# Dilated attention of a two-block transformer: joined maxima handed over earlier, and the last modulation sums moved into the experts' entrance

## The diff under test

`maxima(p + 1)` is issued in the unit before, right behind the `dilated_row_step` that completes its inputs, and so ahead of that unit's modulation products; `dilated_shift` stays where it was. In half 1 the sums of chunks 9 to 11 (TensorE) are taken in the entrance of `moe(0)`, in place of three 512-column matmuls of `keep_warm`; VectorE adds their biases and forms the modulation factors (`mods`) there behind `low(2)`. Half 0 keeps its sums where they were.

```diff
--- before.py
+++ after.py
@@ -1085,6 +1085,10 @@
                 from_pe()
                 link(ts(GT, bank(7, 0, 32), 0.5))
                 low(2)
+                if i == 0:
+                    for n in range(3):
+                        columns_of("ada2", 1, 9 + n, bank(6, 256 + 8 * n, 264 + 8 * n))
+                    mods("ada2", 1)
 
                 def gated(place, n):
 
@@ -1179,10 +1183,11 @@
                 for u in range(12):
                     p, g = u // 3, u % 3
                     if g == 2 and p < 3:
-                        maxima(p + 1)
                         dilated_shift(p + 1, 5 - p % 2)
                     if u + 4 < 12:
                         dilated_row_step(u + 4)
+                    if g == 1 and p < 3:
+                        maxima(p + 1)
                     next(ops, None)
                     if g == 0 and p > 0:
                         finals(4 * half + p - 1, bank(4 + (p - 1) % 2))
@@ -1205,9 +1210,10 @@
                     pair_low(7)
                 for _ in ops:
                     pass
-                dve.wait_ge(S("ada_cols"), c.at("ada") + 3)
-                for n, ch in enumerate(chunks):
-                    columns_of("ada2", 1, ch, bank(6, 8 * n, 8 * n + 8))
+                if half == 0:
+                    dve.wait_ge(S("ada_cols"), c.at("ada") + 3)
+                    for n, ch in enumerate(chunks):
+                        columns_of("ada2", 1, ch, bank(6, 8 * n, 8 * n + 8))
 
             def first_inverted(t):
 
@@ -1263,7 +1269,6 @@
             for half in range(2):
                 qkv("awin", dilated_chunks(half), 9 * half, range(6 * half, 6 * half + 3))
                 dilated_attention(half)
-            mods("ada2", 1)
             shift_logits()
             out_proj(LAT, lambda t: 0, first_inverted)
             moe(0)
@@ -1395,7 +1400,10 @@
                                  start=(r == 0), stop=(r == 1))
                 ins.then_inc(S("logits_T"), 1)
                 mm(bank(2, 0, 128), ones, tri[0], start=True, stop=True)
-                keep_warm(1, 6)
+                if i == 0:
+                    ada(1, bank(6, 256, 264))
+                else:
+                    keep_warm(1, 6)
                 pe.wait_ge(S("logits_sb"), i + 1)
                 for t in range(2):
                     ins = mm(bank(1, 32 * t, 32 * t + 20), R[:, R_LOGITS + 128 * t:R_LOGITS + 128 * t + 128],
@@ -1409,7 +1417,11 @@
                         ins = mm(o, a, hot[t], start=(n == 0), stop=(n + 1 == len(terms)))
                 ins.then_inc(S("p2d"), 1)
                 gate_rows([M2[:, i, 40:48]])
-                keep_warm(2, 6)
+                if i == 0:
+                    for n in range(1, 3):
+                        ada(1, bank(6, 256 + 8 * n, 264 + 8 * n))
+                else:
+                    keep_warm(2, 6)
 
                 from_dve()
                 pe.wait_ge(S("xs_lo"), 2 * i + 2)
@@ -1654,8 +1666,9 @@
                     if u + 4 < 12:
                         rows_of(u + 4)
                 values_of(11)
-                for n in range(3):
-                    ada(1, bank(6, 8 * n, 8 * n + 8))
+                if half == 0:
+                    for n in range(3):
+                        ada(1, bank(6, 8 * n, 8 * n + 8))
 
             def forget_attention():
                 def rows_of(p):
```

## The program it belongs to

```python
ada_in = jax.nn.silu(c)
for i in range(DEPTH):
    mod = (ada_in @ w_ada[i] + b_ada[i]).reshape(b, 6, d)
    sh_m, sc_m, g_m = mod[:, 0, None, :], mod[:, 1, None, :], mod[:, 2, None, :]
    sh_f, sc_f, g_f = mod[:, 3, None, :], mod[:, 4, None, :], mod[:, 5, None, :]
    hm = rmsnorm(x, norm_mix[i]) * (1 + sc_m) + sh_m
    ...                       # i == 0: dilated_mixer, i == 1: forgetting_mixer
    x = x + g_m * y
    hf = rmsnorm(x, norm_ffn[i]) * (1 + sc_f) + sh_f
    x = x + g_f * hierarchical_moe(hf, ...)

# in dilated_group_attention, for each of the 3 dilations
logits = jnp.einsum('znqhd,znkhd->znhqk', qs, kc) + bias
m = jnp.max(logits, axis=-1, keepdims=True)
p = jnp.exp(logits - m)
denom = jnp.sum(p, axis=-1)
out = jnp.einsum('znhqk,znkhd->znqhd', p, vc) / denom
lse = m[..., 0] + jnp.log(denom)
# in dilated_mixer: the three dilations are merged by softmax(lse)
```

## The kernel as it stood

| | |
|---|---|
| median of 3 runs | 1589.39 us (1582.44 to 1594.59) |
| the profiled execution's own time | 1589.57 us |
| its span in the profile | 1587.8 us |
| mean granted TensorE clock | 0.973 |
| PE busy | 1496.2 us (94%) |
| DVE busy | 1012.9 us (64%) |
| ACT busy | 696.9 us (44%) |
| the chain that ended last | PE 80%, DVE 11%, ACT 5%, DMA 2% |

### One profiled run, no edit

The page is one execution under the profiler, slowest core; times in us unless marked ns, Lnnn a source line. Parts: engine busy times, 40 slices in busy tenths (PEclk is TensorE's granted clock), DMA queues, the critical chain, the costliest instruction groups (busy, mean ns, idle before and its releaser), DMA issues.

```text
span 1587.8 us, 19711 instructions
## 1 busy us (share of the span) xinstructions
PE 1496.2 (94%) x7627; PEld 1099.4 (69%) x7627; DVE 1012.9 (64%) x1587; ACT 696.9 (44%) x1125; POOL 191.9 (12%) x208
## 2 busy tenths in 40 slices
PE   5999997999999899999999998999999998899999
PEld 1877772654655454887688876778887876778886
DVE  1429757743475774776667757678776656377776
ACT  3311238312211633554146523356665656456663
POOL 1558621000000202000210010000000005000000
PEclk9999999999999999999999989899999999989999
DMA  9575512102565335565676643098885430088882
GB/s 339 191 250 215 209 54 80 56 1 106 180 244 211 115 112 146 197 249 196 150 222 226 225 143 104 1 321 302 300 294 189 160 132 1 1 282 305 294 311 106
DMA packets 186474, 286.55 MB, mean 180 GB/s; under 512 B 13739, under 2 KB 95115, under 8 KB 186380
## 3 DMA queue, kind: packets, MB, share of 16 engines
q1 hardware_dynamic: 172080, 273.56, 50.0%
q0 software_dynamic: 13200, 8.84, 3.0%
q10 hardware_dynamic: 1100, 2.89, 0.5%
HBM read 283.77 MB, written 1.49 MB: 180 GB/s over the span
## 4 chain that ended last, share of the span: by engine, by line
PE 80%; DVE 11%; ACT 5%; DMA 2%; issue 1%; SPq 0%; DVEq 0%; ACTq 0%
PE ps L1304 40%; PE ps L2840 9%; PE ps L2731 3%; PE ps L2858 3%; PE ps L2860 3%; PE ps L2859 3%; DVE acc L2184 2%; DMA ring<-in_w_ada 2%; ACT ps L2032 2%; PE ps L2764 1%; PE ps L1620 1%; PE ps L2743 1%; DVE small L2397 1%; DVE P L2139 1%; PE ps L2929 1%
## 5 line engine op out<-in xcount | busy, mean ns | idle before, releaser
L1304 PE MATMUL ps<-WB,YP 128*128 128x512 f32 x1196 | 289.6, 396 | 2.7 <-DVE WB L2139 2.7
L1304 PEld LDWEIGHTS ps<-WB,YP 128*128 128x128 f32 x1196 | 228.1, 192 | 51.2 <-issue 2.2
L2139 DVE TENSOR_TENSOR WP<-ring,WP 128x2048 fp32r<-128x2048 f32 (+1 forms) x102 | 219.2, 2164 | 49.0 <-ACT WP L797 48.8
L1304 PE MATMUL ps<-WP,XP 128*128 128x512 f32 x960 | 234.8, 398 | 7.1 <-DVE WP L2139 7.1
L1304 PEld LDWEIGHTS ps<-WP,XP 128*128 128x128 f32 x960 | 179.9, 190 | 46.4 <-DVE XP L2139 5.8
L797 ACT ACTIVATE WP<-ring 128x2048 fp32r<-128x2048 f32 x94 | 179.6, 1915 | 38.1 <-PE ps L1304 38.1
L2139 DVE TENSOR_TENSOR WB<-ring,WB 128x512 fp32r<-128x512 f32 x192 | 128.0, 690 | 85.0 <-ACT WB L651 83.2
L2840 PE MATMUL ps<-ring,XT 128*128 128x512 f32 (+3 forms) x448 | 159.7, 511 | 3.0 <-ACT XT L1975 3.0
L651 ACT ACTIVATE WB<-ring 128x512 fp32r<-128x512 f32 x192 | 114.3, 629 | 53.8 <-PE ps L1304 53.8
L2840 PEld LDWEIGHTS ps<-ring,XT 128*128 128x128 f32 x448 | 81.7, 190 | 72.1 <-issue 63.6
L2184 DVE SCALAR_TENSOR_TENSOR acc<-ring,silu_c,acc 128x512 f32<-128x512 f32 x168 | 127.0, 756 | 4.4
(11 more groups left out here) (406 smaller groups left out, 2238.0 us busy)
## 6 DMA issues: line engine op xcount, KB each, us to landing
ring<-in_w_ada SPq DMA_DIRECT2D x72, 1024.0 KB, 7.4
ring<-in_a_w_in SPq DMA_DIRECT2D x36, 1024.0 KB, 5.0
ring<-in_w_gate SPq DMA_DIRECT2D x64, 512.0 KB, 4.0
ring<-in_w_up SPq DMA_DIRECT2D x64, 512.0 KB, 5.1
ring<-in_w_down SPq DMA_DIRECT2D x32, 1024.0 KB, 6.0
ring<-in_w_in SPq DMA_DIRECT2D x24, 1024.0 KB, 9.5
ring<-in_b_w_in SPq DMA_DIRECT2D x12, 1024.0 KB, 5.0
ring<-in_w_out SPq DMA_DIRECT2D x8, 1024.0 KB, 5.1
```

What stands on the lines that cost most here:

```text
L1304: ins = mm(dst, x(a), w(b), start=(start and n == 0), stop=(stop_ and n == 2))
L2139: return v.tensor_tensor(out_, a, b, op)
```

## Timing with the edit

The edit saved 1.0% of the run time.

| | before | after |
|---|---|---|
| median | 1589.18 us (1581.9 to 1597.9, 20 runs) | 1575.65 us (1563.99 to 1591.96, 20 runs) |
| ratio of the times | | 0.9898, 95% interval 0.9875 to 0.992 |
| span of the profiled execution | 1587.8 us | 1565.6 us |
| PE busy | 1496.2 us (94%) | 1481.6 us (95%) |
| DVE busy | 1012.9 us (64%) | 1010.9 us (65%) |

As a share of 1589.18 us it is 16.2 us less (12.7 to 19.9).

A forecast was written before the change was run, and what follows sets the result against it. TensorE and VectorE handing work back and forth were taken as the bound: 3 (half 0) + 5 (half 1) + 2.5 (projection) = 10.5 us off 1589.4, about 1579; predicted 1579.5 us, range 1570 to 1588.

The forecast's parts named there:

- Step 1, the waits on the path: Handovers to each new pair of heads: TensorE's waits for the joined maxima go, 3 us in half 0, 5 in half 1.
- The discount for VectorE's own chain: Handovers: gain counted a little under the waits of 3.2 and 5.7 us, as VectorE's work is the chain late in half 1.
- Step 2, the clock: Half 1: fewer gaps possibly grant a better clock, some gain lost to VectorE; no separate size, forecast set at 1579.5 us.
- Step 3, the earlier start of the projection: Output projection: starts behind the split of its eighth weight block, not the last two products and the sums; 2.5 us.
- Step 4, the entrance as neutral: Experts' entrance: unused matmuls of 2.54 us give way to two chunks' sums, 2.1 us; nothing gained, TensorE waits for VectorE anyway.
- the strongest way to a slower kernel: Entrance and first experts: one-column sums lower the clock, VectorE operations delay the first expert; over 12 us, 1592; slower 0.04.
- The rival that the clock alone did it: Both halves: filling TensorE's waits keeps the clock at 1.00 and saves 6 to 13 us with late maxima; no chance given.
- The rival that the delay was slack: Six handovers: delay mostly slack, gain from a luckier clock; later maxima stay within 3 us of before; no chance given.

The follow-up runs named there:

- the second trace of before: The kernel before, unchanged, traced once more for a second look at its clock and waits: 1591.41 us in a single execution.

## Review

### Why the prediction came out inside its range, with a sum that was a third too small

**The main cause.** The kernel got faster because the joined maxima of each new pair of heads are handed to TensorE two modulation products earlier. With this part alone the kernel took 1577.25 us against 1590.35 us, 13.7 us less by the ratio of 0.9914 (0.9882 to 0.9946). With the moved sums alone it took 1589.22 us, 1.9 us less, at 0.9988 (0.9962 to 1.0013). The whole change gave 15.1 us on the same chip and 16.2 us over 20 runs; 1575.65 us was measured where 1579.5 us had been forecast. The chance of 0.86 was put on a change within 1%; the ratio of 0.9898 lies just beyond 1%, with an interval (0.9875 to 0.992) on both sides of it, so that the runs do not settle that question.

**Step 1, the waits on the path: right.** The prediction read TensorE's waits for the joined maxima, 3.2 us in half 0 and 5.7 in half 1, as time on the path, and gave 3 + 5 us for it. After the change no such wait is left. The delay without the clock shows where the maxima were left late and unused matmuls filled TensorE's waits: half 0 took 62.32 us at a clock of 0.99, and with early maxima 59.11 us at 1.00, 3.2 us less. In half 1 early maxima saved 7.0 us (68.23 to 61.26 us with the sums in their old place, 65.80 to 58.84 us with them moved); 3.0 of it is the clock behind the handovers (worked out under step 2), 3.9 the handovers themselves. So 7.1 us instead of 8. The discount for VectorE's own chain was the right thought, and a little too small: TensorE's wait for the shift that VectorE computes next grew from 0.8 to 2.6 us in half 1.

**Step 2, the clock: named, and left out of the sum. This is the term that failed.** The prediction spoke of "a better clock" as a possibility and set it against losses to VectorE. It is regular. In all three traces in which the maxima came late and TensorE waited idle, the clock was low behind the last handover of half 0 and the last two of half 1 (in one of them 0.64, 0.81 and 0.63 over 4 us each); the waits there were 1.3, 1.6 and 2.8 us. In the one trace with the waits filled by matmuls it stayed at 1.00 behind all three of half 1. Behind the last two handovers of half 1 the same 8 row-score matmuls took 1.58 us instead of 0.85, and the 16 of the values 1.58 or 1.91 instead of 1.02. Behind the second handover of half 1 the surplus is (1.58 - 1.02) + (1.58 - 0.85) + (1.10 - 0.82) = 1.6 us, and behind the third (1.03 - 0.60) + (1.91 - 1.02) + (1.06 - 0.92) = 1.5 us: 3.0 us. In half 0 it is what is left of 63.56 - 59.11 = 4.4 us, 1.2 us. Together 4.3 us. The busy times say nearly the same: with early maxima TensorE's busy time for the same matmuls was 1.6 us shorter in half 0 (59.53 to 57.95) and 3.1 in half 1 (61.27 to 58.19, and 58.35 to 55.26 with the sums moved), 4.6 us in all; the other 6.8 us are idle time. With early maxima two traces of three kept 0.99 or 1.00 through both halves; in the third the clock fell behind the last wait for the shift in half 1, at a price of 2.4 us (61.27 against 58.84 us). So the 4.3 us are what is saved when the clock holds.

The Trainium skill's page "TensorE: Matmul & The Clock Gate" names in its section "Part 1: The HAM clock gate" two states of the array's clock, 1.2 and 2.4 GHz. The trace agrees: 4 us slices show 0.50, 1.00, or a mix of them, and the group of 8 takes 0.85 us, 1.58 us, or something between where the clock changes within it. The same page, under "A second HAM failure mode: psum-queue depth-cycling", tells of a kernel in which short idle times between groups of matmuls made the clock go up and down. What is seen here agrees in kind: the low stretches that recur lie behind waits of 1.3, 1.6 and 2.8 us.

**Step 3, the earlier start of the projection: right.** 2.5 us were forecast and 2.42 us measured: at a clock of 1.00 half 1 took 61.26 us with the sums in their old place and 58.84 with them moved. But the projection behind it also got shorter, from 29.80 to 28.33 us, since its clock was 0.94 with the sums of three chunks just ahead of it and 1.00 without. That is 1.5 us more, again by the clock. That the sums cause it is not shown: in the trace with filled waits they stood ahead of the projection too, and it took 28.18 us at 1.00.

**Step 4, the entrance as neutral: right.** With the unused matmuls it took 39.74 and 39.76 us, and 40.23, 39.59 and 39.14 us with the sums in their place. The fear behind the strongest way to a slower kernel, that the sums would keep the clock down there and the five VectorE operations would delay the first expert, came true in part: in the kernel after 10 us of the entrance ran at 0.50, and the sums of two chunks took 3.21 us there where the prediction had counted 2.1. The stretch as a whole changed by no more than 0.6 us either way, because the first 24 matmuls of the experts then ran at full speed, 5.69 us instead of 7.31. That too is not shown to be the sums' doing: with the unused matmuls in place and the waits in the halves filled those 24 took 5.71 us.

**The sum again.** Waits 7.1, clock in the halves 4.3, start of the projection 2.4, its clock 1.5: 15.3 us. Measured were 15.1 us (11.0 to 19.2) and 16.2 us (12.7 to 19.9). The closeness should not be overrated: the terms come from single traces, and the runs with the sums alone gave 1.9 us, 2.1 more to 6.0 less than before, where the last two terms add up to 3.9. The forecast had 10.5 us, which is near the parts that don't come from the clock, 9.5.

**The rival that the clock alone did it** falls with the filled waits: with TensorE kept busy while it waited the kernel took 1587.56 us, 2.5 us less (0.9984, 0.9958 to 1.001, at most 6.7 us), not 13. The median alone would be weak evidence, as that kernel's trace also had 12 us at 0.50 ahead of the first handover of half 1; the 3.2 us by which its half 0 was longer at a clock of 0.99 show the delay's own cost. **The rival that the delay was slack** falls with the opposite experiment. Two more products ahead of each handover, 9.1 us of delay in all, cost 31 us (1623.75 against 1593.59 us; by the ratio 1.0196, 1.0145 to 1.0246), with a clock of 0.84 and 0.73 in the two halves (12 us of the second at 0.50 lie ahead of its first handover; behind them it was 0.74). I had expected 5 to 12 us of that run: the same missing term, and there it was the larger one: TensorE's waits for the maxima grew by 8.2 us, its busy time in the two halves by 25.2, for the same number of matmuls.

**What stays open.** The split of half 1's 7.0 us into wait and clock is worked out from traces, not measured by a run of its own. With early maxima TensorE also waited once for 1.8 us, for the shift, and the clock fell behind that wait in one trace of three; what decides it is not known. Why the two first traces differ by 22 us in span is only partly the change: about 10 us are stretches at the lower clock ahead of the first handovers, which the second trace of before does not have. Such a stretch also stood in half 1 of two other traces with late maxima (the one with filled waits and the one with the maxima later still), and in none of the three with early maxima. What sets them off was not tested.

### What to carry to other kernels

When two engines pass work back and forth, issue the small operation that the other one waits for as soon as its inputs are complete, ahead of bulk work that nobody waits for. Price a wait of TensorE with the work behind it as well: in a stage of many small matmuls, look in the trace at how long the next groups take compared with the same groups elsewhere, and add that surplus where it recurs. Don't take one trace's difference for the gain: two traces of one kernel had halves that differed by 4.5 and 5.8 us, and the untouched stretch ahead of them ended between 741 and 758 us.

### What the runs showed of the hardware that was not expected

Waits of 1.3, 1.6 and 2.8 us, between stretches of small matmuls, were followed by the lower clock level (1.2 GHz) in three traces of three; behind waits of 0.9 and 1.0 us the clock stayed at full speed in all three, behind one of 1.2 us in two. The delay's cost grew faster than the delay: the change took 11.3 us of it away (six times 1.52 us of products, 2.1 us of splitting) and gave 11.4 us in the two halves, 9.1 us more of it cost 31 us in all, and the mean granted clock of half 1 went from 1.00 (early, 0.94 in one trace) over 0.95 (late, 0.86 in one trace) to 0.73 (later still; 0.74 behind a stretch of 12 us at 0.50 ahead of its first handover). Sums with one column also went with a lower clock in the work behind them: with the sums just ahead, the projection's first 48 matmuls took 12.67 to 12.69 us in four traces, and 11.20 to 11.24 us in the three without them; in a fifth trace with the sums they took 11.05.
